# A program of its own for the first feed-forward body of each layer, in a two-layer encoder trunk

## The chip, the cores and the metric

The kernel runs on one core of one Trainium2 chip. The metric is the device time of one execution in microseconds (us); lower is better. Engines are named as in the profile: PE is TensorE (matmuls), PEld its weight loads, DVE VectorE, ACT ScalarE, POOL GpSimd, SP SyncE, which here only issues DMAs.

## What is computed

The input x has 256 tokens of 2048 float32 features. Layer 0 mixes tokens by a gated recurrence and dilated attention, layer 1 by differential attention. After each mixer stands the same feed-forward part (FFN), with D_FF = 5632, and RMS norms around both:

```python
def swiglu(h, w_gate, w_up, w_down):
    return (jax.nn.silu(h @ w_gate) * (h @ w_up)) @ w_down
...
        x = x + rms_norm(m.astype(x.dtype), norm_mix_post[layer])
        h = rms_norm(x, norm_ffn_pre[layer])
        f = swiglu(h, ffn_w_gate[layer], ffn_w_up[layer], ffn_w_down[layer])
        x = x + rms_norm(f.astype(x.dtype), norm_ffn_post[layer])
```

## The kernel before

**Rounded pairs.** Every float32 product is made of three passes on rounded operands: high x high, high x low, low x high. A weight block of 512 rows by 512 columns (1 MB) lands in a buffer by a DMA of SP; ACT rounds it into `w_hi` (L1045), DVE subtracts to make `w_lo` (L1728), and PE multiplies: 12 matmuls of 512 columns for 128 tokens (a unit has 12 or 24). There are four `w_hi` and three `w_lo`, so a block can be rounded only when PE is done with the block four (or three) units back. Tokens are rounded in the same way when they have been transposed: ACT makes `y_hi` (`block_high`, L1254) and DVE `y_lo` (`operand_lo`, L1745).

**The FFN.** D_FF is cut into 11 blocks of 512 columns. The gate and up products of block 0, the *head*, are eight ordinary units (`boundary`, `head_end`); its last is the *last up* unit. Then follow 10 *bodies* per layer. A body computes gate and up of the next block by a Strassen-like scheme: 14 quarter products (`P1A` ... `P7B`), with sums of weights as right operands (`P5`, `P6`, `P7`, `P4`) and sums of token quarters as left operands (`S1A` ... `S4B`), and in between the four *down products* `d0` to `d3` of the block before. A down product takes two token halves, so 24 matmuls. A body has 14 x 12 + 4 x 24 = 264 large matmuls. The tokens of the block before are first turned by eight transposes (`turn`), after `P1B`.

**Sums.** Weight sums are made in the buffers, some by DVE (`form`, L1741, for `P5A`, `P6A`, `P6B`, `P4B`), some by accumulating DMAs that POOL issues (`transfer`, L2257, for `P5B`, `P7A`, `P7B`, `P4A`). The token sums are wanted once per layer, in the first body: `left_total` (DVE, L1757 to L1784), `left_high` (ACT, L1261) and `left_low` (DVE, L1792, L1794) make and round them. They are spread over the end of the head and the first body.

**Order.** Each engine runs its own list, written by hand: `block(body)` once each for ACT, PE and DVE, with branches on `body.first`, and `head_end` for the end of the head. An instruction that waits holds up all behind it on its engine. In the first body the down products need no seed in their banks. SP issues the loads in the order of `LOADS`; those of `EARLY` are issued while the head still runs. There are eight load buffers: `raw0` to `raw2`, `gx`, `queries`, `gq` (which also holds the gain of the post norm, `POST_GAIN`), and the two halves of `xs`, which are spilled to memory (L886) during the bodies and loaded again after them (L892). `place_loads` gives each load the buffer that comes free first.

Of the kernel before, what the change touches and what calls it, by code (L numbers as in the profile page):

```python
# [53 lines left out]
POST_GAIN = 5  # L54
# [51 lines left out]
FORMS_AHEAD = FORMS[:0]  # L106
# [51 lines left out]
def loads_of(body):  # L158

    return tuple(name for name in LOADS if not (body.first and name in EARLY))  # L160

# [20 lines left out]
class Plan:  # L182
# [157 lines left out]
def head_end(slots, body):  # L340
# [14 lines left out]
    tasks = half(gate, 0) + [Task("early_load", src=body, what=EARLY[2])] + [total(name) for name in TOTALS[:3]]  # L355
    tasks += high_ahead(gate.u - 1, gate) + low_ahead(gate.u - 1, gate) + [left(name) for name in HEAD_LEFT[0]]
    tasks += half(gate, 1) + gate.post + half(up, 0) + [total(TOTALS[3]), Task("spill", 2 * body.layer + 1, slot=up)]
    tasks += high_ahead(gate.u, up) + half(up, 1) + up.post + low_ahead(gate.u, up)
    tasks += [Task("form", src=body, what=name) for name in FORMS_AHEAD] + [left(name) for name in HEAD_LEFT[1]]
# [36 lines left out]
def boundary(b, before, after):  # L396
# [19 lines left out]
    tasks += [hi(u + 11), lo(u + 10), turn(3, 1), lo(u + 11), square(0, 0), hi(u + 12)] + half(a4, 1)  # L416
# [98 lines left out]
def make_plan():  # L515
    plan, before = Plan(), None
    for layer in range(2):
# [14 lines left out]
        plan.head_units.append([slot.u for slot in head])  # L532
        plan.bodies += NF - 1
# [46 lines left out]
def place_loads(plan):  # L580
# [43 lines left out]
def trunk(nc, x, norm_mix_pre, norm_mix_post, norm_ffn_pre, norm_ffn_post,  # L624
# [9 lines left out]
    with ExitStack() as ctx:  # L634
# [225 lines left out]
        def _(sp):  # L860
# [93 lines left out]
            def load_slot(slot):  # L954
# [5 lines left out]
                else:  # L960
                    load(slot.u, src)

            def task_of(task):
                if task.kind == "tile_unit" or task.kind == "half" and task.t == 0 and task.passes[0] == 0:
                    load_slot(task.slot)
                elif task.kind == "early_load":
                    if task.what == EARLY[0]:
                        sp.wait_ge(s_done, plan.heads_of[task.src.layer])
                    elif task.what == EARLY[2]:
                        counts = plan.y_counts[2 * task.src.layer + 1]  # L970
                        sp.wait_ge(yg_pool, counts["pool"])
                        sp.wait_ge(yg_dve, counts["dve"])
# [40 lines left out]
        def _(act):  # L1013
# [299 lines left out]
            def block(body):  # L1313
# [8 lines left out]
                if not body.first:  # L1322
                    unload(body.prev, 2, 0)
                seed(body, 0, 1)
                if not body.first:
                    unload(body.prev, 2, 1)
# [6 lines left out]
                if body.first:  # L1333
                    left_high("S1B", body.layer)
# [6 lines left out]
                if body.first:  # L1341
                    left_high("S2B", body.layer)
# [4 lines left out]
                if body.first:  # L1347
                    left_high("S4B", body.layer)
                high(body, "P3B")
                if body.first:  # L1350
                    left_high("S3A", body.layer)
                    left_high("S3B", body.layer)
# [23 lines left out]

            act.dma_start(pre[:, :, :], pre_T).then_inc(pre_in, 16)
# [3 lines left out]
            for part in plan.parts:  # L1381
# [4 lines left out]
                for body in part.bodies:  # L1386
                    block(body)
# [7 lines left out]
        def _(pe):  # L1395
# [189 lines left out]
            for part in plan.parts:  # L1585
# [106 lines left out]
                for body in part.bodies:  # L1692
# [6 lines left out]
        def _(dve):  # L1699
# [379 lines left out]
            def block(body):  # L2079
# [4 lines left out]
                if not body.first:  # L2084
                    gated(body.prev, 0)
                if not body.first:
                    gated(body.prev, 1)
                form(body, "P5A")
                low(body, "d0")
                if body.first:  # L2090
                    for name in TOTALS[4:]:
                        left_total(name, body.layer)
# [5 lines left out]
                if body.first:  # L2098
                    left_low("S1B", body.layer)
# [26 lines left out]

            for section in plan.parts:
# [4 lines left out]
                for body in section.bodies:  # L2132
# [175 lines left out]
```

## Time and profile before

| | us |
|---|---|
| median of 3 runs | 2176.39 (2174.54 to 2178.85) |
| the profiled execution, its own time | 2174.88 |
| its span, first to last instruction | 2173.1 |
| PE busy in that span | 2145.7 |
| DVE busy | 1700.2 |
| ACT busy | 1490.0 |

The profiled execution is 1.8 us longer than its span, and 1.5 us below the median of the runs. Mean granted TensorE clock: 0.996 of full speed. All times in the rows are us from the start of the span. The bodies of layer 0 lie between about 423 and 1039, those of layer 1 between about 1525 and 2141.

### The profile page before, as it was taken

The numbers are of one execution on the slowest core, as the hardware profiler recorded it, in microseconds if no ns is written. First come the engines' busy times: TensorE is split into PE (matmuls) and PEld (weight loads), VectorE is DVE, ScalarE is ACT, GpSimd is POOL, SyncE is SP. The second block draws the span as 40 slices with busy tenths as digits, with TensorE's granted clock in tenths as the row PEclk, the third lists the DMA queues.
The fourth block names the chain that finished last, engine by engine and source line by source line (L and its number), as shares of the span: only waits on it lengthen the run. The fifth ranks groups of instructions, "written<-read, shape, count | busy, mean of one in ns | idle before, by whom it ended". The sixth has DMA issues, their size and how long they took to land.

```text
span 2173.1 us, 26552 instructions
## 1 busy us (share of the span) xinstructions
PE 2145.7 (99%) x9771; PEld 1767.7 (81%) x9771; DVE 1700.2 (78%) x1538; ACT 1490.0 (69%) x1774; POOL 228.7 (11%) x274
## 2 busy tenths in 40 slices
PE   9999999999999999999999999999999999999998
PEld 7888888778888888888887787788788888888886
DVE  5577467898988888888755656677998888888886
ACT  6677544777777777777655555547677777777774
POOL 0851000000000000000021001001000000000001
PEclk9999999999999999999999999999999999999999
DMA  9545446789999999998564454557899999999984
GB/s 310 190 154 191 155 137 211 242 261 277 264 265 263 302 288 279 282 288 240 177 213 143 150 171 138 187 171 245 244 281 267 303 284 279 284 287 266 266 258 155
DMA packets 226559, 508.82 MB, mean 234 GB/s; under 512 B 13736, under 2 KB 16384, under 8 KB 214656
## 3 DMA queue, kind: packets, MB, share of 16 engines
q1 hardware_dynamic: 214192, 422.68, 55.1%
q0 software_dynamic: 11520, 83.89, 19.5%
q8 instruction: 79, 1.29, 0.2%
q10 hardware_dynamic: 720, 0.56, 0.1%
q14 instruction: 48, 0.39, 0.0%
HBM read 416.92 MB, written 6.29 MB: 195 GB/s over the span
## 4 chain that ended last, share of the span: by engine, by line
PE 93%; DVE 2%; issue 1%; ACT 1%; DMA 1%; SPq 1%; ACTq 0%; POOLq 0%; POOL 0%; DVEq 0%
PE acc L1438 32%; PE acc L1657 20%; PE sc L1451 20%; PE pv L1451 10%; PE acc L1451 5%; PE tp L1465 2%; PE sc L1551 1%; DVE w_lo L1728 1%; PE pv L1580 1%; PE sc L1547 1%; PE pv L1575 1%; DMA raw<-in_ev_w_in 1%; ACT h_hi L1091 0%; PE sc L1530 0%; PE pv L1530 0%
## 5 line engine op out<-in xcount | busy, mean ns | idle before, releaser
L1728 DVE TENSOR_TENSOR w_lo<-raw,w_hi 128x2048 fp32r<-128x2048 f32 x259 | 592.2, 2293 | 103.2 <-PE acc L1438 41.6
L1045 ACT ACTIVATE w_hi<-raw 128x2048 fp32r<-128x2048 f32 x259 | 495.9, 1916 | 135.8 <-PE acc L1438 43.3
L1438 PE MATMUL acc<-w_hi,h_hi 128*128 128x512 f32 x936 | 260.6, 400 | 3.0 <-ACT h_hi L1015 3.0
L1438 PE MATMUL acc<-w_lo,h_hi 128*128 128x512 f32 x936 | 251.8, 391 | 1.0 <-DVE w_lo L1728 0.7
L1438 PE MATMUL acc<-w_hi,h_lo 128*128 128x512 f32 x936 | 251.2, 390 | 0.1
L1728 DVE TENSOR_TENSOR w_lo<-xs,w_hi 128x2048 fp32r<-128x2048 f32 x92 | 210.2, 2288 | 35.9 <-PE acc L1657 20.4
L1438 PEld LDWEIGHTS acc<-w_lo,h_hi 128*128 128x128 f32 x936 | 175.1, 188 | 39.5 <-DVE w_lo L1728 2.3
L1438 PEld LDWEIGHTS acc<-w_hi,h_lo 128*128 128x128 f32 x936 | 175.4, 188 | 37.5 <-DVE h_lo L1703 0.6
L1438 PEld LDWEIGHTS acc<-w_hi,h_hi 128*128 128x128 f32 x936 | 170.6, 188 | 37.2 <-issue 5.8
L1045 ACT ACTIVATE w_hi<-xs 128x2048 fp32r<-128x2048 f32 x92 | 176.1, 1914 | 22.7 <-DVE xs L1741 6.8
L1311 ACT ACTIVATE yacc<-acc 128x512 f32<-128x512 f32 x160 | 95.3, 596 | 132.5 <-PE acc L1657 132.5
L1657 PE MATMUL acc<-w_hi,y_hi 128*128 128x512 f32 x640 | 173.6, 394 | 7.2 <-ACT y_hi L1254 7.2
L1657 PE MATMUL acc<-w_hi,y_lo 128*128 128x512 f32 x640 | 171.5, 390 | 3.4 <-DVE y_lo L1745 3.4
L1657 PE MATMUL acc<-w_lo,y_hi 128*128 128x512 f32 x640 | 173.3, 393 | 0.0
L1657 PEld LDWEIGHTS acc<-w_hi,y_hi 128*128 128x128 f32 x640 | 121.2, 190 | 33.1 <-ACT w_hi L1045 8.0
L1657 PEld LDWEIGHTS acc<-w_hi,y_lo 128*128 128x128 f32 x640 | 120.3, 188 | 29.5 <-DVE y_lo L1745 4.5
L1657 PEld LDWEIGHTS acc<-w_lo,y_hi 128*128 128x128 f32 x640 | 121.9, 190 | 25.6
L1728 DVE TENSOR_TENSOR w_lo<-gx,w_hi 128x2048 fp32r<-128x2048 f32 x52 | 119.0, 2289 | 24.3 <-PE acc L1657 19.4
L1728 DVE TENSOR_TENSOR w_lo<-queries,w_hi 128x2048 fp32r<-128x2048 f32 x52 | 119.0, 2288 | 19.0 <-PE acc L1657 13.4
L1728 DVE TENSOR_TENSOR w_lo<-gq,w_hi 128x2048 fp32r<-128x2048 f32 x46 | 105.3, 2288 | 16.0 <-PE acc L1657 10.2
L1045 ACT ACTIVATE w_hi<-queries 128x2048 fp32r<-128x2048 f32 x52 | 99.7, 1917 | 21.8 <-DVE queries L1741 7.7
L1045 ACT ACTIVATE w_hi<-gx 128x2048 fp32r<-128x2048 f32 x52 | 99.7, 1917 | 18.9 <-DVE gx L1741 6.8
(293 smaller groups left out, 3624.8 us busy)
## 6 DMA issues: line engine op xcount, KB each, us to landing
raw<-in_od_w_in SPq DMA_DIRECT2D x48, 1024.0 KB, 5.1
raw<-in_ffn_w_gate SPq DMA_DIRECT2D x38, 1024.0 KB, 11.2
raw<-in_ffn_w_up SPq DMA_DIRECT2D x38, 1024.0 KB, 9.0
raw<-in_ev_w_in SPq DMA_DIRECT2D x37, 1024.0 KB, 5.4
raw<-in_ffn_w_down SPq DMA_DIRECT2D x36, 1024.0 KB, 7.6
xs<-in_ffn_w_down SPq DMA_DIRECT2D x28, 1024.0 KB, 7.4
xs<-in_ffn_w_up SPq DMA_DIRECT2D x28, 1024.0 KB, 7.6
raw<-xs POOLq DMA_DIRECT2D x18, 1024.0 KB, 13.4
```

The costliest lines, as they stand in the source:

```text
L1045: act.activation(w_hi[u % HI][:, :, :], raw[place.buf][:, :, :], ACT.Copy).then_inc(hi_done, 1)
L1311: act.activation(yacc[:, t, j * KC:(j + 1) * KC], down_banks[k], ACT.Copy).then_inc(drained[k], 1)
L1438: mm = pe.matmul(acc[n % 2][t][:, :], operand(lhs, a, k, t), w[:, k, :], start=first and k == 0 and j == 0, stop=last and k == KT - 1 and ...
L1451: mm = pe.matmul(bank, a[:, k, :], w[:, k, :], start=start and k == 0 and j == 0, stop=stop and k == KT - 1 and j == 2, skip_group_check=c ...
L1465: ins = pe.transpose(dst, src, ident[:, :])
L1547: mm = pe.matmul(sc[:, t, :], q[:, kt, t * P:(t + 1) * P], k[:, kt, task.i % 2, :], start=True, stop=True)
L1551: mm = pe.matmul(sc[:, :, :].rearrange("p m t -> p (m t)"), q[:, kt, t * P:(t + 1) * P], k[:, kt, :, :].rearrange("p m t -> p (m t)"), sta ...
L1575: mm = pe.matmul(pv[:, 0, t * HD:(t + 1) * HD], probT[:, j, t * P:(t + 1) * P], v[:, j, task.i * HD:(task.i + 1) * HD], start=j == 0, stop ...
L1580: mm = pe.matmul(pv[:, 0, 0:CV], flat_pt[:, j * P:(j + 1) * P], v[:, j, hd * CV:(hd + 1) * CV], start=j == 0, stop=j == 1)
L1657: mm = pe.matmul(down_banks[k], a[:, kt, t * P:(t + 1) * P], w[:, kt, :], start=body.first and i == 0 and kt == 0, stop=i == 2 and kt == K ...
L1728: dve.tensor_tensor(w_lo[u % LO][:, :, :], raw[plan.place[u].buf][:, :, :], w_hi[u % HI][:, :, :].bitcast(F32), ALU.subtract).then_inc(lo_ ...
```

## The change

The first body of each layer gets lists of its own, `first_block`, on ACT, PE and DVE, and the branches on `body.first` leave `block`. In it:

- ACT rounds the turned tokens (`block_high`) ahead of the weight sum of `P5A`; DVE rounds the first half of them (`block_low`) ahead of forming that sum;
- `d3` stands after `P5B` on PE, where it stood after `P2A`; `d2` stays last;
- the rounding of `S2A` and `S4A` goes from the head into the body, the totals `S1A` and `S3A` go a little earlier in the head, and the totals of the B half are spread out;
- `form(P4B)` goes from after `P6A` to after `P2A`, and the two `upper_part` sums go from before `P4A` to before `d2`;
- the first body's loads have their own order, with `u0` ahead of `d1` and `u1`, and `d3` ahead of `g1`; four are early. The last up weight lands in `gq`, and `u2`, `g0` in the `raw` buffers; the wait for the post gain's users goes with `gq`;
- in the head DVE makes `w_lo` of `P1A` ahead of the gate-up product (`up.post`).

```diff
+FIRST_ENTRIES = ("P1B", "P1A", "d0", "P5A", "d1", "P5B", "d3", "P6A", "P6B", "P3B",
+                 "P7A", "P7B", "P3A", "P2A", "P4A", "P2B", "P4B", "d2")
...
-EARLY = LOADS[:3]
+FIRST_LOADS = ("d0", "g2", "u2", "g0", "u0", "d1", "u1", "u3", "d3", "g1", "g3", "d2")
+EARLY = FIRST_LOADS[:4]
...
-LEFT = ("S1A", "S2A", "S4A", "S1B", "S2B", "S4B", "S3A", "S3B")
+LEFT = ("S1A", "S1B", "S2A", "S4A", "S2B", "S4B", "S3A", "S3B")
...
-HEAD_LEFT = (LEFT[:1], LEFT[1:3])
+HEAD_LEFT = LEFT[:1]
...
-    tasks = half(gate, 0) + [Task("early_load", src=body, what=EARLY[2])] + [total(name) for name in TOTALS[:3]]
...
-    tasks += half(gate, 1) + gate.post + half(up, 0) + [total(TOTALS[3]), Task("spill", 2 * body.layer + 1, slot=up)]
-    tasks += high_ahead(gate.u, up) + half(up, 1) + up.post + low_ahead(gate.u, up)
...
+    tasks = half(gate, 0) + [total(TOTALS[2])]
+    tasks += high_ahead(gate.u - 1, gate) + low_ahead(gate.u - 1, gate) + [left(name) for name in HEAD_LEFT]
+    tasks += half(gate, 1) + gate.post + half(up, 0) + [Task("early_load", src=body, what=name) for name in EARLY[2:]] + [total(TOTALS[3]), Task("spill", 2 * body.layer + 1, slot=up)]
+    tasks += high_ahead(gate.u, up) + half(up, 1) + low_ahead(gate.u, up) + up.post
...
+                take(task.slot.u, (POST_GAIN,) if task.slot.u in plan.last_ups else range(RAW), (("lo", task.slot.u + 1, task.slot.u),))
```

ACT's list begins so:

```diff
+            def first_block(body):
+
+                block_high(body, 0)
+                block_high(body, 1)
+                high(body, "P5A")
+                left_high("S1B", body.layer)
+                high(body, "d1")
+                unload(body, 0, 0)
+                high(body, "P5B")
+                unload(body, 0, 1)
+                copy(body, "P1")
+                left_high("S2A", body.layer)
+                left_high("S4A", body.layer)
+                high(body, "d3")
+                high(body, "P6A")
...
```

PE's, of which the rest is the order of `FIRST_ENTRIES`:

```diff
+                def first_block(body):
+
+                    quarter_product(body, "P1B")
+                    turn(body, 0)
+                    turn(body, 1)
+                    quarter_product(body, "P1A")
+                    down(body, 0)
+                    quarter_product(body, "P5A")
+                    down(body, 1)
+                    quarter_product(body, "P5B")
+                    down(body, 3)
+                    quarter_product(body, "P6A")
...
```

And DVE's:

```diff
+            def first_block(body):
+
+                low(body, "d0")
+                block_low(body, 0)
+                form(body, "P5A")
+                block_low(body, 1)
+                left_total("S1B", body.layer)
+                low(body, "P5A")
+                low(body, "d1")
+                left_low("S1B", body.layer)
+                low(body, "P5B")
+                form(body, "P6A")
+                low(body, "d3")
+                form(body, "P6B")
...
```

How the lists move is shown for layer 0; layer 1 is alike.

**ACT, from the silu of the head into the first body.** `w_hi2<-gx` is `d0`, `w_hi3<-raw1` the summed weight of `P5A`, `y_hi<-tp0` and `y_hi<-tp1` the turned tokens; `y_hi<-probT` and `lefts0<-rgx` are `S2A` and `S4A`. Before:

```order
L1045 ACTIVATE w_hi2<-gx 128x2048
L1261 ACTIVATE y_hi<-probT 128x4x128
L1261 ACTIVATE lefts0<-rgx 128x512
L1045 ACTIVATE w_hi3<-raw1 128x2048
L1254 ACTIVATE y_hi<-tp0 128x4x128
L1254 ACTIVATE y_hi<-tp1 128x4x128
```

In the changed kernel:

```order
L1051 ACTIVATE w_hi2<-gx 128x2048
L1260 ACTIVATE y_hi<-tp0 128x4x128
L1260 ACTIVATE y_hi<-tp1 128x4x128
L1051 ACTIVATE w_hi3<-raw1 128x2048
L1267 ACTIVATE lefts1<-yacc 128x512
```

The tokens now come right after the weight of `d0`, and the weight of `P5A` behind them.

**DVE, the same place.** `tok` is the gate-up product, `raw1<-raw1,...` the forming of `P5A`'s sum, `y_lo<-tp0` and `y_lo<-tp1` the turned tokens. Before, right after the two `tok` rows:

```order
L1728 TENSOR_TENSOR w_lo2<-raw1,w_hi1 128x2048
L1792 SCALAR_TENSOR_TENSOR y_lo<-probT,y_hi 128x4x128
L1794 TENSOR_TENSOR lefts0<-rgx,lefts0 128x512
L1741 TENSOR_TENSOR raw1<-raw1,raw0 128x2048
L1728 TENSOR_TENSOR w_lo0<-gx,w_hi2 128x2048
L1778 TENSOR_TENSOR yacc<-yacc 128x512
L1780 TENSOR_TENSOR yacc<-yacc 128x512
L1782 TENSOR_TENSOR yacc<-yacc 128x512
L1784 TENSOR_TENSOR yacc<-yacc 128x512
L1728 TENSOR_TENSOR w_lo1<-raw1,w_hi3 128x2048
L1745 TENSOR_TENSOR y_lo<-tp0,y_hi 128x4x128
L1745 TENSOR_TENSOR y_lo<-tp1,y_hi 128x4x128
```

In the changed kernel, up to `w_lo` of `d3` (`w_lo1<-gx`):

```order
L2110 SCALAR_TENSOR_TENSOR tok<-acc11,small,stage 128x512
L1791 TENSOR_TENSOR w_lo0<-gx,w_hi2 128x2048
L1808 TENSOR_TENSOR y_lo<-tp0,y_hi 128x4x128
L1804 TENSOR_TENSOR raw1<-raw1,raw2 128x2048
L1808 TENSOR_TENSOR y_lo<-tp1,y_hi 128x4x128
L1841 TENSOR_TENSOR yacc<-yacc 128x512
L1791 TENSOR_TENSOR w_lo1<-raw1,w_hi3 128x2048
L1791 TENSOR_TENSOR w_lo2<-gq,w_hi0 128x2048
L1857 TENSOR_TENSOR lefts1<-yacc,lefts1 128x512
L1791 TENSOR_TENSOR w_lo0<-queries,w_hi1 128x2048
L1804 TENSOR_TENSOR raw1<-raw1,xs 128x2048
L1791 TENSOR_TENSOR w_lo1<-gx,w_hi2 128x2048
```

`y_lo` of the first half stands ahead of `P5A`'s sum, and `w_lo` of `d3` comes as the sixth long pass after it.

**SP, the loads around the spill** (`out_0<-xs`). Before, `d3` is the load `raw0<-in_ffn_w_down`, behind both other loads that wait for DVE:

```order
L886 DMA out_0<-xs 128x2048 x2
L898 DMA raw1<-in_ffn_w_gate 128x4x512
L898 DMA raw2<-in_ffn_w_up 128x4x512
L898 DMA raw0<-in_ffn_w_up 128x4x512
L898 DMA xs<-in_ffn_w_down 128x4x512
L898 DMA xs<-in_ffn_w_up 128x4x512
L898 DMA gx<-in_ffn_w_gate 128x4x512
L898 DMA xs<-in_ffn_w_gate 128x4x512
L898 DMA raw0<-in_ffn_w_down 128x4x512
```

In the changed kernel `d3` is `gx<-in_ffn_w_down`, free once `w_lo` of `d0` is made:

```order
L904 DMA raw1<-in_ffn_w_gate 128x4x512
L892 DMA out_0<-xs 128x2048 x2
L904 DMA raw2<-in_ffn_w_up 128x4x512
L904 DMA gq<-in_ffn_w_down 128x4x512
L904 DMA xs<-in_ffn_w_up 128x4x512 x2
L904 DMA gx<-in_ffn_w_down 128x4x512
L904 DMA gq<-in_ffn_w_gate 128x4x512
L904 DMA gx<-in_ffn_w_gate 128x4x512
```

One load, `g0`, went ahead of the spill, and `d3` went ahead of `g1` and `g3`.

## Rows read from the trace of the kernel before

**Rows 1.** The page: busy time, share of the span, instructions of an engine.

```profile
PE 2145.7 (99%) x9771; PEld 1767.7 (81%) x9771; DVE 1700.2 (78%) x1538; ACT 1490.0 (69%) x1774; POOL 228.7 (11%) x274
```

**Rows 2.** Waits of PE: us in total, times, longest.

```profile
PE acc L1657 <- ACT y_hi L1254: 7.2, 2, 3.7
PE acc L1657 <- DVE y_lo L1745: 3.4, 2, 1.8
```

**Rows 3.** PE in order of time, layer 0's first body: start, us, what [idle before <-releaser].

```profile
423.23 1.07 PE L1451 MATMUL sc<-w_hi,h_hi 128*128 128x512 f32 x4
...
426.75 1.17 PE L1451 MATMUL sc<-w_hi,h_hi 128*128 128x512 f32 x4
...
433.24 2.04 PE L1657 MATMUL acc<-w_hi,y_hi 128*128 128x512 f32 x4 [3.51 <-ACT y_hi L1254]
...
438.50 1.19 PE L1657 MATMUL acc<-w_hi,y_lo 128*128 128x512 f32 x4 [1.77 <-DVE y_lo L1745]
...
443.87 1.08 PE L1451 MATMUL pv<-w_hi,y_hi 128*128 128x512 f32 x4
...
492.84 1.07 PE L1451 MATMUL sc<-w_hi,h_hi 128*128 128x512 f32 x4
...
553.58 1.07 PE L1451 MATMUL sc<-w_hi,h_hi 128*128 128x512 f32 x4
```

**Rows 4.** The same view, layer 1's first body.

```profile
1528.59 1.17 PE L1451 MATMUL sc<-w_hi,h_hi 128*128 128x512 f32 x4
...
1544.35 1.07 PE L1451 MATMUL pv<-w_hi,y_hi 128*128 128x512 f32 x4
```

**Rows 5.** Stretches: us, PE, PEld, DVE, ACT, POOL busy, granted clock, DMA share, GB/s.

```profile
434.00:436.00 2.00, 2.00 (x7) 1.52 (x6) 1.93 (x4) 2.00 (x3) 0.84 (x1) 0.50 1.05 209
```

**Rows 6.** ACT in order of time.

```profile
406.68 1.92 ACT L1045 ACTIVATE w_hi<-raw 128x2048 fp32r<-128x2048 f32 x1 [3.77 <-DMA raw<-in_ffn_w_up]
...
430.70 1.91 ACT L1045 ACTIVATE w_hi<-raw 128x2048 fp32r<-128x2048 f32 x1 [5.96 <-DVE raw L1741]
...
496.20 1.09 ACT L1254 ACTIVATE y_hi<-tp 128x512 fp32r<-128x512 f32 x2 [0.27 <-PE tp L1465]
```

**Rows 7.** DVE in order of time.

```profile
423.66 1.40 DVE L2047 SCALAR_TENSOR_TENSOR tok<-acc,small,stage 128x512 f32<-128x512 f32 x2
424.98 2.28 DVE L1728 TENSOR_TENSOR w_lo<-raw,w_hi 128x2048 fp32r<-128x2048 f32 x1
427.18 0.68 DVE L1792 SCALAR_TENSOR_TENSOR y_lo<-probT,y_hi 128x512 fp32r<-128x512 f32 x1
427.78 0.68 DVE L1794 TENSOR_TENSOR lefts<-rgx,lefts 128x512 fp32r<-128x512 f32 x1
428.38 2.28 DVE L1741 TENSOR_TENSOR raw<-raw 128x2048 f32<-128x2048 f32 x1
```

**Rows 8.** DMA issues, six stretches: KB, us from issue to landing.

```profile
raw<-in_ffn_w_down SPq DMA_DIRECT2D x1, 1024.0 KB, 5.1
gx<-in_ffn_w_gate SPq DMA_DIRECT2D x1, 1024.0 KB, 15.8
gq<-in_ffn_w_gate SPq DMA_DIRECT2D x1, 1024.0 KB, 16.2
gx<-in_ffn_w_gate SPq DMA_DIRECT2D x1, 1024.0 KB, 14.5
xs<-in_ffn_w_up SPq DMA_DIRECT2D x1, 1024.0 KB, 17.7
queries<-gq POOLq DMA_DIRECT2D x1, 1024.0 KB, 11.1
```

**Rows 9.** POOL and SP in order of time: transfer P5B; gain and reload of layer 1.

```profile
422.15 1.06 POOL L2257 DMA_DIRECT2D queries<-gq  x1 [4.51 <-DVE w_lo L1728]
...
2128.89 3.05 SPq L892 DMA_DIRECT2D xs<-out  x2
...
2146.22 1.29 POOL L2161 TENSOR_TENSOR yacc<-yacc,gq 128x512 f32<-128x512 f32 x1 [46.98 <-ACT junk L1061]
```

**Rows 10.** DMA queues from 420 to 425: packets, MB, share of 16 engines.

```profile
q1 hardware_dynamic: 974, 1.93, 104.7%
```

More of the change, by code:

```diff
@@ L158, in loads_of @@
 def loads_of(body):
-    return tuple(name for name in LOADS if not (body.first and name in EARLY))
+    return FIRST_LOADS[len(EARLY):] if body.first else LOADS
 class Part:
@@ L1320, in high_next @@
                         hi(u)
-                if not body.first:
-                    unload(body.prev, 2, 0)
+                unload(body.prev, 2, 0)
                 seed(body, 0, 1)
-                if not body.first:
-                    unload(body.prev, 2, 1)
+                unload(body.prev, 2, 1)
                 high(body, "P5A")
@@ L1385, in _ @@
                     continue
-                for body in part.bodies:
+                first_block(part.bodies[0])
+                for body in part.bodies[1:]:
                     block(body)
@@ L2082, in low_next @@
                     lo(body.base + len(ENTRIES) + ENTRIES.index(name))
[L2084 to L2087, printed above, removed]
+                gated(body.prev, 0)
+                gated(body.prev, 1)
                 form(body, "P5A")
                 low(body, "d0")
-                if body.first:
-                    for name in TOTALS[4:]:
-                        left_total(name, body.layer)
                 low(body, "P5A")
@@ L2125, in block @@
                 low_next("P1A")
+            def first_block(body):
[11 more added lines that the diff above has]
+                form(body, "P6B")
+                left_low("S2A", body.layer)
+                left_low("S4A", body.layer)
+                left_total("S3B", body.layer)
+                left_total("S2B", body.layer)
+                low(body, "P6A")
+                left_total("S4B", body.layer)
+                left_low("S2B", body.layer)
+                low(body, "P6B")
+                left_low("S4B", body.layer)
+                low(body, "P3B")
+                left_low("S3A", body.layer)
+                low(body, "P7A")
+                left_low("S3B", body.layer)
+                low(body, "P7B")
+                low(body, "P3A")
+                low(body, "P2A")
+                form(body, "P4B")
+                low(body, "P4A")
+                low(body, "P2B")
+                low(body, "P4B")
+                upper_part(body, 1)
+                upper_part(body, 0)
+                low(body, "d2")
+                low(body.next, "P1B")
+                low(body.next, "P1A")
             for section in plan.parts:
@@ L2131, in _ @@
                     continue
-                for body in section.bodies:
+                first_block(section.bodies[0])
+                for body in section.bodies[1:]:
                     block(body)
```

81 lines of the change are left out of this document (51 added, 30 removed).

## The prediction

> **What bounds the kernel now.** I read the page first. PE is busy for 2145.7 of 2173.1 us [rows 1], so an edit that changes no matmul can only win back where PE stands or runs slowly. The list of PE's waits says where: its two longest entries are pairs, one wait for each layer, `y_hi` 7.2 and `y_lo` 3.4 us [rows 2]. Both are the turned tokens of `d0` in the first body. So I read PE in order of time there. In layer 0 the last matmul before `d0` is over at about 429.7, PE stands 3.51 us for `y_hi`, and three passes later 1.77 us for `y_lo` [rows 3]. The idle time is not all: between the two waits the granted clock is 0.50, which is 1.2 GHz, right after PE had stood [rows 5].
>
> The whole loss is best taken as a difference. The second body, 22 dozen large matmuls and the turn, takes 553.58 - 492.84 = 60.74 us. `P1B` and the turn take 426.75 - 423.23 = 3.52 of it, so a dozen takes (60.74 - 3.52) / 21 = 2.725 us [rows 3]. `P1A` and `d0` are three dozen, 8.17 us, but `P5A` begins 443.87 - 426.75 = 17.12 us after `P1A`: **8.95 us lost**. In layer 1 it is 1544.35 - 1528.59 - 8.17 = **7.59 us** [rows 4]. Check: the first body takes 492.84 - 423.23 = 69.61 us, 8.87 more than the second [rows 3]. In all 16.5 us, 0.76% of the time; I find no other stall in the bodies.
>
> Why are the tokens late? ACT has the weight of `P5A` ahead of them, and waits 5.96 us for the sum that DVE forms [rows 6]; DVE gets to that sum at 428.38, behind `w_lo` of `P1A`, `S2A` and `S4A` [rows 7]. No load is late there, it is the order of two lists.
>
> **The change, part by part.**
>
> *Tokens first: minus 16.5 us.* In the second body ACT has only to wait for the transposes: its pair of 1.09 us begins at 496.20, when `P1A` would begin at 492.84 + 3.52 = 496.36 [rows 3, 6]. Laid on the first body, that is 426.59, with the first half done at about 427.15 and the second at 427.7. DVE is free by then: the gate-up pair, which needs the last half of the head (423.23), ends by 424.0, one long pass of 2.20 us (424.98 to 427.18, [rows 7]) makes `w_lo` of `d0` by 426.2. `y_lo` of half 0 then is there at 427.8, and that of half 1, behind the sum for `P5A`, at 427.8 + 2.2 + 0.6 = 430.6. PE wants the first at 426.75 + 2.725 = 429.5 and the second at 434.0. Both waits go, and the slow clock with them.
>
> *The head: 0.* `w_lo` of `P1A` goes ahead of the gate-up product. Its price, 2.2 us, is covered: DVE reached the gate-up product at 423.66 and the other pass at 424.98 [rows 7], and PE takes neither before `P1B` is over at 425.95. If the cover were gone, PE would wait for the gate-up product, at most 2.2 us a layer. The last up weight is issued earlier, so ACT's wait of 3.77 us for it [rows 6] goes; nothing on PE hung on that.
>
> *`d3` after `P5B`, and the sums moved.* The same 264 matmuls, so 0 on PE by itself. But the first body held 9 us of room for DVE that is now gone, so I count DVE's list. From 427.15 to the end of `w_lo` of `P4A` there are 16 long passes (12 roundings, 4 sums) of 2.20 and 13 short ones of 0.60 us (427.18 to 427.78 to 428.38, [rows 7]), so 43.0 us. Add 0.75 where DVE must wait until ACT (1.92 us, [rows 6]) has rounded the sum just formed, less two short passes, and 0.2 for sums that depend on each other: 471.1. PE comes to `P4A` after 16 dozen, and to its second pass 0.91 later: 426.75 + 43.6 + 0.9 = 471.25. DVE arrives with 0.1 us in hand: with none. **From here on each microsecond that DVE waits in the first half of this body is one of PE.** Its own error (0.12 more for each short pass would be 1.6 us) goes into the range.
>
> *`d3`'s load: plus 1.8 us a layer, the open size.* It goes into `gx`, free at 426.2, so it is issued 426.2. DVE reaches `w_lo` of `d3` after 5 long and 4 short passes and the 0.75: 427.15 + 11.0 + 2.4 + 0.75 = 441.3, and wants `w_hi`, 1.92 us of ACT, by then. So the load must land by 439.4, 13.2 us after its issue. Before, this load took 5.1 us, in its old place. But the new place is among POOL's accumulating transfers, and the loads `g3` and `g1` that were issued among them took 15.8, 16.2 and, in layer 1, 14.5 us; the slowest near, `u3`, 17.7 [rows 8]. The bounds are thus 5.1 us, no wait, and 17.7, a wait of 4.5. I take 15, nearest to the three loads with the same neighbours: a wait of 1.8 us, 3.6 for both layers.
>
> *The other loads: 0.* `P5B`'s transfer is issued no later than before (422.15, [rows 9]), and landed 11.1 us after, at 433.3 [rows 8]; ACT wants it at 434.3, d1's and the token passes being ahead. If it came at 435.5 instead, DVE would wait 1 us more. `u0` is issued ahead of `d1` and wanted at 427.8, as before.
>
> *After the bodies: 0.* With the new buffers, the gain of the post norm comes free one pair of blocks later, when `xs` does, about 2128.9 in layer 1, and is wanted at 2146.2 [rows 9]. Even 17 us would just do.
>
> **The sum.** 16.5 - 3.6 = 12.9 us. From the profiled execution's 2174.9 that makes 2162.0, and from the median, 1.5 us above it, **2163.5 us**. Each layer's first body would take about 62.5 us.
>
> **The rivals.**
>
> *`d3` is in time.* Then nothing is given back: 2176.4 - 16.5 = 2159.9 us. For it: the other half of the loads issued there takes less, and `P7A`'s transfer is now issued 4 us after `d3`'s load, so it may not be ahead of it. Against: no load with three transfers around it had under 14.5 us in the first body. What POOL's queue and SP's do to each other shows from 420 to 425: a transfer had been issued at 422.15 [rows 9], and only SP's queue moved bytes, 1.93 MB [rows 10]. So what is at hand seems to be drained before the other gets its turn. The Trainium skill ("DMA: Bandwidth & Descriptors", Queues, rings and completion order) has each DMA engine alternate between its queues packet by packet. By that rule the load would have its turns among `P5B`'s and `P7A`'s packets and land in time, and the sum would be this rival's; the row from 420 to 425 does not agree with it.
>
> *The new wait is as long as the old (no change).* `d3` lands some 20 us after its issue, as `P5B`'s transfer slips too: DVE waits 7 us, PE loses 7.2, twice: 2174 to 2176. No load in the rows takes so long.
>
> *`d3` starves and the clock falls (slower).* Place: PE at the first pass of `d3`, 426.75 + 7 x 2.725 = 445.8. If its load needed 24 us, until 450.2, `w_hi` would be there at 452.1: DVE waits 10.8 us, and PE stands 6.3 us at `d3`. The 3.5 us of idle before cost clock as well: what layer 0 lost above its idle was 8.95 - 3.51 - 1.77 = 3.7 us. So 10.8 + 3.7 = 14.5 a layer, 29 in all, less 16.5: 2189 us. It turns slower than before at about 21 us of landing. The Trainium skill ("TensorE: Matmul & The Clock Gate", Part 1) calls the lower rate the default that activity releases, and says that idle gaps bring it back; the row at 434 agrees, 0.50 after 3.5 us of standing. Against this rival: 21 us is beyond every load in the rows.
>
> **How the numbers follow.** Forecast, landing between 13.2 and 17.7 us, so 0 to 4.5 us a layer: 0.52. In time: 0.30. Landing later but still a gain over 0.2%: 0.07. As long as before: 0.06. Slower: 0.05. A measurement of this kernel can tell about 0.2%, 4.4 us, from no change. So faster 0.89, same 0.06, slower 0.05. The range goes from 2159.9 less 1 us for the spread of the runs, to 2176.4 - 16.5 + 9.0 = 2168.9: 2158.9 to 2169.
>
> **What would show it.** Right: no wait for `y_hi` or `y_lo` at the first product of `d0`, `P5A` 8.2 us after `P1A`, no clock of 0.50 there, first bodies of 61 to 64 us, and PE's small waits all on `w_lo`, from `P6A` on, behind an idle ACT before `w_hi` of `d3` that a DMA of `in_ffn_w_down` ends. Wrong: if `P5A` comes later than 436 in layer 0, or if PE waits for `w_hi` of `d3` itself, or if DVE's list has gaps elsewhere, for `P5B` or `P7A`. If there is no wait at all on `w_lo`, the first rival holds.

## The result, and the profile after

The changed kernel takes **2158.68 us** (median of 4 runs, 2158.61 to 2159.99) beside 2175.47 for the kernel before in the same session (4 runs, 2174.22 to 2178.85): ratio 0.9922, 95% interval 0.9905 to 0.9939. Its span is 2156.8 us, 16.3 less than before. The forecast was 2163.5 us with a range from 2158.9 to 2169; the result lies just below it, at the first rival, "`d3` is in time" (2159.9).

PE's time in the page, beside [rows 1]:

```profile
PE 2141.2 (99%) x9771; PEld 1765.4 (82%) x9771; DVE 1698.2 (79%) x1538; ACT 1489.6 (69%) x1774; POOL 230.7 (11%) x274
```

PE's waits after the change, the whole list (us in total, times, longest); the two pairs of [rows 2] are gone, and the list has none on `w_lo`:

```profile
PE acc L1477 <- ACT h_hi L1021: 2.6, 1, 2.6
PE acc L1439 <- POOL gq L2330: 1.5, 1, 1.5
PE acc L1477 <- ACT y_hi L1260: 0.8, 2, 0.4
PE tp L1504 <- DVE h_lo L1808: 0.2, 1, 0.2
```

PE in order of time, layer 0's first body, and the two turns of layer 1 that enclose its first body (answers to [rows 3, 4]):

```profile
422.46 1.07 PE L1490 MATMUL sc<-w_hi,h_hi 128*128 128x512 f32 x4
...
425.19 1.04 PE L1504 MATMUL tp<-ident,tok 128*128 128x128 f32 x8
425.98 1.17 PE L1490 MATMUL sc<-w_hi,h_hi 128*128 128x512 f32 x4
...
428.80 1.07 PE L1696 MATMUL acc<-w_hi,y_hi 128*128 128x512 f32 x4
...
434.24 1.07 PE L1490 MATMUL pv<-w_hi,y_hi 128*128 128x512 f32 x4
...
469.60 1.07 PE L1490 MATMUL sc<-w_hi,h_hi 128*128 128x512 f32 x4
470.77 1.20 PE L1490 MATMUL sc<-w_lo,h_hi 128*128 128x512 f32 x4
...
486.35 1.03 PE L1504 MATMUL tp<-ident,tok 128*128 128x128 f32 x8
...
1518.59 1.03 PE L1504 MATMUL tp<-ident,tok 128*128 128x128 f32 x8
...
1579.74 1.03 PE L1504 MATMUL tp<-ident,tok 128*128 128x128 f32 x8
```

`P5A` begins 8.26 us after `P1A`, where it took 17.12. I measure a first body from its turn (the eight transposes, `tp<-ident,tok ... x8`) to the next body's: before 69.61 and 68.23 us (turns at 425.96 and 495.57, 1527.80 and 1596.03), now 486.35 - 425.19 = 61.16 and 61.15. So **8.45 us are won in layer 0 and 7.08 in layer 1**. Between the bodies nothing moved: from the turn that closes layer 0's first body to the one that opens layer 1's it is 1032.23 us before and 1032.24 now, and from the last turn to the end 577.07 and 577.06. The other 0.77 us of the 16.3 lie ahead of the first turn, and I don't count them as the change's: in the profiles of the changed kernel and of those below that differ from it only later, this turn begins anywhere between 423.47 and 425.80, and in `only_tokens`, whose head is that of the kernel before, at 423.89.

The stretch that had clock 0.50 in [rows 5] (us, PE, PEld, DVE, ACT, POOL busy, granted clock, DMA share, GB/s):

```profile
434.00:436.00 2.00, 2.00 (x10) 1.67 (x9) 2.00 (x2) 2.00 (x3) 0.00 (x0) 1.00 1.04 218
```

DVE and ACT in order of time:

```profile
426.45 0.69 DVE L1808 TENSOR_TENSOR y_lo<-tp,y_hi 128x512 fp32r<-128x512 f32 x1 [0.84 <-ACT y_hi L1260]
...
431.33 2.29 DVE L1791 TENSOR_TENSOR w_lo<-raw,w_hi 128x2048 fp32r<-128x2048 f32 x1 [0.78 <-ACT w_hi L1051]
...
440.87 2.29 DVE L1791 TENSOR_TENSOR w_lo<-gx,w_hi 128x2048 fp32r<-128x2048 f32 x1
...
468.44 2.28 DVE L1791 TENSOR_TENSOR w_lo<-raw,w_hi 128x2048 fp32r<-128x2048 f32 x1
```

```profile
425.82 1.09 ACT L1260 ACTIVATE y_hi<-tp 128x512 fp32r<-128x512 f32 x2 [6.11 <-PE tp L1504]
...
437.84 1.91 ACT L1051 ACTIVATE w_hi<-gx 128x2048 fp32r<-128x2048 f32 x1
```

Two rows carry the answer. ACT begins `w_hi` of `d3` at 437.84 with no wait for the load. And DVE's `w_lo` of `P4A` ends at 470.72, where PE would have come to its second pass at 469.60 + 0.91 = 470.51: it starts 0.26 us late, the only stall that I find in this body.

SP, POOL (the transfers of `P5B` and `P7A`) and the landing of `d3`'s load in layer 0 (landing row: KB, us from issue):

```profile
425.64 0.37 SPq L904 DMA_DIRECT2D gx<-in_ffn_w_down  x1
```

```profile
417.15 1.06 POOL L2347 DMA_DIRECT2D queries<-raw  x1 [0.25 <-issue]
430.09 0.86 POOL L2347 DMA_DIRECT2D raw<-xs  x1 [11.87 <-DMA xs<-in_ffn_w_up]
```

```profile
gx<-in_ffn_w_down SPq DMA_DIRECT2D x1, 1024.0 KB, 9.7
```

The load landed at 435.3, 2.5 us before ACT wanted it; in layer 1 it took 10.6 us. The transfer of `P5B` had been issued at 417.15, 5 us earlier than before, and landed at 428.2, when the load was already on its way; that of `P7A` was issued 4.5 us behind the load, and in layer 1 6.0 us behind it.

### The profile page after: what moved, and what is told of

The parts are those of the page before. It is cut to its first block, busy times and chain, and to the rows that moved or that the text cites. A ratio compares the mean times of both kernels' runs of the same rounds, so it can differ in the third digit from the quotient of the medians.

```text
span 2156.8 us, 26554 instructions
## 1 busy us (share of the span) xinstructions
PE 2141.2 (99%) x9771; PEld 1765.4 (82%) x9771; DVE 1698.2 (79%) x1538; ACT 1489.6 (69%) x1774; POOL 230.7 (11%) x274
## 4 chain that ended last, share of the span: by engine, by line
PE 95%; DVE 2%; issue 1%; ACT 1%; DMA 1%; SPq 0%; ACTq 0%; POOLq 0%; POOL 0%; DVEq 0%
PE acc L1477 34%; PE acc L1696 20%; PE sc L1490 20%; PE pv L1490 10%; PE acc L1490 5%; PE tp L1504 3%; PE sc L1590 1%; DVE w_lo L1791 1%; PE pv L1619 1%; PE sc L1586 1%; PE pv L1614 1%; DMA raw<-in_ev_w_in 0%; PE sc L1569 0%; PE pv L1569 0%; ACT h_hi L1097 0%
## 5 line engine op out<-in xcount | busy, mean ns | idle before, releaser
L1791 DVE TENSOR_TENSOR w_lo<-raw,w_hi 128x2048 fp32r<-128x2048 f32 x263 | 601.6, 2293 | 100.2 <-PE acc L1477 41.5
L1051 ACT ACTIVATE w_hi<-raw 128x2048 fp32r<-128x2048 f32 x263 | 503.7, 1916 | 120.4 <-PE acc L1477 45.6
L1791 DVE TENSOR_TENSOR w_lo<-xs,w_hi 128x2048 fp32r<-128x2048 f32 x88 | 201.2, 2288 | 31.3 <-PE acc L1696 20.4
L1051 ACT ACTIVATE w_hi<-xs 128x2048 fp32r<-128x2048 f32 x88 | 168.5, 1915 | 23.9 <-PE acc L1490 8.1
L1791 DVE TENSOR_TENSOR w_lo<-gq,w_hi 128x2048 fp32r<-128x2048 f32 x54 | 123.5, 2288 | 24.4 <-PE acc L1696 19.6
L1791 DVE TENSOR_TENSOR w_lo<-queries,w_hi 128x2048 fp32r<-128x2048 f32 x50 | 114.4, 2287 | 15.5 <-PE acc L1696 10.2
L1051 ACT ACTIVATE w_hi<-gq 128x2048 fp32r<-128x2048 f32 x54 | 103.5, 1917 | 23.6 <-DVE gq L1804 11.6
L1791 DVE TENSOR_TENSOR w_lo<-gx,w_hi 128x2048 fp32r<-128x2048 f32 x46 | 105.2, 2288 | 15.6 <-PE acc L1696 10.2
L1490 PE MATMUL sc<-w_hi,h_hi 128*128 128x512 f32 x400 | 108.9, 394 | 0.0
```

The lines of the kernel that those rows point to most:

```text
L1051: act.activation(w_hi[u % HI][:, :, :], raw[place.buf][:, :, :], ACT.Copy).then_inc(hi_done, 1)
L1490: mm = pe.matmul(bank, a[:, k, :], w[:, k, :], start=start and k == 0 and j == 0, stop=stop and k == KT - 1 and j == 2, skip_group_check=c ...
L1791: dve.tensor_tensor(w_lo[u % LO][:, :, :], raw[plan.place[u].buf][:, :, :], w_hi[u % HI][:, :, :].bitcast(F32), ALU.subtract).then_inc(lo_ ...
```

## The experiments

The kernel before ran beside each set: 2173.73, 2173.35 and 2172.57 us. The changed kernel's own runs spread by several us in the last set (2156.47 to 2161.04), while its first bodies repeat within 0.02 us in its two profiles, so I compare the time and, from each profile, the first bodies, turn to turn. For the edits of the changed kernel I give the difference from the bodies of `changed`, and in the last three rows from those of `changed_again`:

| kernel | us | ratio to before (95%) | first body, layer 0 | layer 1 |
|---|---|---|---|---|
| before | | | 69.61 | 68.23 |
| changed | 2158.68 | 0.9922 (0.9905 to 0.9939) | 61.16 | 61.15 |
| changed_again | 2158.05 | 0.9930 (0.9915 to 0.9944) | 61.16 | 61.17 |
| tokens_last | 2160.80 | 0.9939 (0.9924 to 0.9954) | 63.04 | 63.02 |
| only_tokens | 2171.17 | 0.9989 (0.9980 to 0.9999) | 67.93 | 67.98 |
| d3_back | 2162.86 | 0.9949 (0.9934 to 0.9964) | 63.77 | 63.76 |
| p4b_early | 2160.07 | 0.9936 (0.9920 to 0.9953) | 62.68 | 62.71 |
| extra_pass | 2161.85 | 0.9945 (0.9930 to 0.9960) | 63.47 | 63.47 |
| late_form | 2157.27 | 0.9924 (0.9908 to 0.9941) | 61.13 | 61.14 |
| late_hi | 2165.33 | 0.9972 (0.9959 to 0.9985) | 69.01 | 61.13 |
| late_lo | 2174.83 | 1.0007 (0.9998 to 1.0016) | 68.70 | 69.92 |
| head_back | 2159.82 | 0.9937 (0.9920 to 0.9954) | 62.42 | 62.41 |
| loads_back | 2158.02 | 0.9928 (0.9913 to 0.9943) | 61.44 | 61.58 |
| p4b_last | 2157.19 | 0.9925 (0.9910 to 0.9939) | 60.79 | 60.79 |

Two theories stood against each other. A: the stall was the order of the tokens, the rest of the change is worth 0, as my sum had it. B: the stall had given DVE the time that it needs, and only the other parts of the change replace it. A second question was what holds a load.

### The order of the tokens, alone and undone

In the kernel before, for the first body (the other bodies stay):

```diff
+                    block_high(body, 0)      # ACT, ahead of high(body, "P5A")
+                    block_high(body, 1)
...
+                    low(body, "d0")          # DVE
+                    block_low(body, 0)
+                    form(body, "P5A")
+                    block_low(body, 1)
+                    for name in TOTALS[4:]:
+                        left_total(name, body.layer)
+                    low(body, "P5A")
```

> The kernel before with only the order of the tokens changed in the first body: ACT rounds them ahead of the weight of `P5A`, DVE takes `w_lo` of `d0`, the first token half, the sum of `P5A`, the second half. `d3`, `form(P4B)`, the left sums and the loads stay as before. Theory A, which the prediction's own sum says (tokens first: minus 16.5, the rest 0 or a loss): 2159 us. Theory B (the room that the stall gave DVE is needed, and only the moved `d3` and the spread sums replace it): DVE has 13 long passes of 2.2 and 11 short of 0.6 us from 428.4 to the end of `w_lo` of `P7B`, 464.3 with the wait for ACT; PE without a stall wants it at 457.7. So PE loses 6.6 of the 8.95 us that it gains in layer 0, and of the 7.59 in layer 1: 3.3 us in all, about 2172 us, with PE's waits spread over `w_lo` of `P5A` to `P7B`.

Measured: first bodies of 67.93 and 67.98 us, 1.68 and 0.25 shorter than before, together **1.9 of the 15.5 us** (2171.17 us, ratio 0.9989). Theory B, and even less than its 3.3. The longest entry of PE's waits in this kernel (both layers), and the DVE row of `w_lo` of `P7B` in layer 0:

```profile
PE pv L1455 <- DVE w_lo L1732: 5.2, 4, 2.4
```

```profile
459.81 2.28 DVE L1732 TENSOR_TENSOR w_lo<-gq,w_hi 128x2048 fp32r<-128x2048 f32 x1
```

The waits for the tokens are gone, those for `w_lo` of weights have come. DVE ends that pass 462.09 - 423.89 = 38.2 us after the turn; the count of 24 passes had said 464.3 - 425.96 = 38.3. One of the waits, 2.37 us at `P5A`, hangs on my leaving the four totals ahead of its `w_lo`. Spread totals without the rest were not tried; but from 423.0 to the end of that pass the profile lists no gap of DVE, so spreading them would shift this wait and not shorten DVE's list.

The other way round, in the changed kernel:

```diff
-                block_high(body, 0)
-                block_high(body, 1)
                 high(body, "P5A")
+                block_high(body, 0)
+                block_high(body, 1)
...
                 low(body, "d0")
-                block_low(body, 0)
                 form(body, "P5A")
-                block_low(body, 1)
                 left_total("S1B", body.layer)
                 low(body, "P5A")
+                block_low(body, 0)
+                block_low(body, 1)
```

> The changed kernel with only the order of the tokens undone: ACT rounds the summed weight of `P5A` ahead of the turned tokens, DVE forms and rounds it ahead of both token passes; `d3`, the left sums and the loads stay as changed. Theory (the stall before `d0`'s products was this order): DVE ends the sum at 427.9, ACT its `w_hi` at 429.8 and the tokens at 430.4, where PE wants them at 428.8: 1.6 us of standing, and the third pass 0.5 us for `y_lo`, 2.1 us a layer. So 2158.7 + 4 = 2163 us if the clock stays, up to 2170 if it falls to 1.2 GHz behind the stand as it did before the change (3.7 us more in layer 0). Rival (the gain came from what was moved out of the head and from `d3`, not from this order): no wait for `y_hi`, 2159 us.

Measured: 1.88 and 1.87 us a layer. PE's waits at `d0`, both layers, are 2.9 and 0.5 us in all, where they were 7.2 and 3.4 [rows 2]:

```profile
PE acc L1696 <- ACT y_hi L1260: 2.9, 2, 1.4
...
PE acc L1696 <- DVE y_lo L1808: 0.5, 2, 0.3
```

The granted clock stays 1.00 behind a stand of 1.43 us; it had been 0.50 behind 3.51 [rows 5]. So the order of the tokens is a part of the stall, but most of it had gone already: here DVE begins `P5A`'s sum 0.3 us after the turn (424.18 - 423.84), before the change 2.4 us after it (428.38 - 425.96). What lies ahead of the sum had changed: `S2A` and `S4A` left their place there, and `w_lo` of `P1A` is made while DVE would wait for the second half of the gate-up product. The share of each was not tested here.

### What keeps the gain: room on DVE

`d3` back after `P2A`, on PE, ACT, DVE and among the loads:

```diff
-FIRST_ENTRIES = ("P1B", "P1A", "d0", "P5A", "d1", "P5B", "d3", "P6A", "P6B", "P3B",
-                 "P7A", "P7B", "P3A", "P2A", "P4A", "P2B", "P4B", "d2")
+FIRST_ENTRIES = ("P1B", "P1A", "d0", "P5A", "d1", "P5B", "P6A", "P6B", "P3B",
+                 "P7A", "P7B", "P3A", "P2A", "d3", "P4A", "P2B", "P4B", "d2")
```

> The changed kernel with `d3` (its matmuls, its roundings, its load) back after `P2A`; the tokens stay first. Theory B: PE reaches `P6A` 5.45 us earlier (two dozen matmuls) and DVE only 2.2 us earlier, so the slack of 0.45 to 0.7 us that DVE's `w_lo` has from `P6B` to `P7B` becomes minus 2.6 to 2.8: PE waits 2.8 us by `P7B`, and the 0.26 us at `P4A` goes: 2.5 us a layer, 2163.8 us. Theory A (the same 264 matmuls, no wait): 2158.7 us.

Measured: 2.61 us a layer. The only waits of PE that the profile lists in layer 0's first body are on `w_lo` of `P6A` and `P6B`:

```profile
447.48 1.19 PE L1490 MATMUL sc<-w_lo,y_hi 128*128 128x512 f32 x4 [1.75 <-DVE w_lo L1791]
...
450.88 1.20 PE L1490 MATMUL sc<-w_lo,lefts 128*128 128x512 f32 x4 [0.39 <-DVE w_lo L1791]
```

`d3` costs DVE one pass of 2.2 us and gives PE two dozen matmuls, 5.45 us: moved forward it is 3.25 us of room for DVE ahead of `P6A`.

`P4B`'s sum ahead of `w_lo` of `P3B`, which is its place in the kernel before (there it follows `w_lo` of `P6B`, not of `P6A`):

```diff
                 left_low("S4B", body.layer)
+                form(body, "P4B")
                 low(body, "P3B")
...
                 low(body, "P2A")
-                form(body, "P4B")
                 low(body, "P4A")
```

> The changed kernel with only the sum of `P4B` formed ahead of `w_lo` of `P3B` instead of after `P2A`. If DVE is the engine that sets PE's pace there with 0.45 us in hand at `P7B`, 2.2 us more ahead of it make PE wait 1.75 us, and the stall of 0.26 us at `P4A` goes: 1.5 us a layer, 2161.7 us. If DVE has more room than the slack at `P7B` says: 2158.7 us.

Measured: 1.52 and 1.56 us, and in each layer one wait, on `w_lo` of `P3B`.

A pass added to DVE's list:

```diff
-                low(body, "d3")
+                low_twice(body.u["d3"])
```

> The changed kernel, where DVE makes `w_lo` of `d3` twice in the first bodies (the second pass waits for the first and writes the same values). If a microsecond of DVE there is one of PE: 2.3 us more, of which PE has at `P4A` already 0.26 us too little: 2.3 us a layer, 2163.3 us, with PE's waits on `w_lo` from `P6A` on. If DVE has room that its list does not show: 2158.7 us.

Measured: 2.31 and 2.32 us in the two layers: a microsecond of DVE is one of PE there.

The head:

```diff
-    tasks += high_ahead(gate.u, up) + half(up, 1) + low_ahead(gate.u, up) + up.post
+    tasks += high_ahead(gate.u, up) + half(up, 1) + up.post + low_ahead(gate.u, up)
```

> The changed kernel with the head's gate-up product ahead of `w_lo` of `P1A` again. If the head is worth nothing, as forecast: the time of the changed kernel, 2157 us, within 0.5. If the order is needed, because DVE now comes 0.8 us idle to `y_lo` and every pass ahead of it is on the path: up to 1.3 us a layer, 2159.6 us.

Measured: 1.26 and 1.24 us a layer, the rival's value. `w_lo` of `P1A` now follows the product, and everything behind it comes 1.26 us later. First DVE of this kernel, whose turn begins at 423.63, then `y_lo` of `changed_again`, whose turn begins at 423.65:

```profile
421.78 2.28 DVE L1791 TENSOR_TENSOR w_lo<-raw,w_hi 128x2048 fp32r<-128x2048 f32 x1
...
426.18 0.68 DVE L1808 TENSOR_TENSOR y_lo<-tp,y_hi 128x512 fp32r<-128x512 f32 x1
```

```profile
424.92 0.69 DVE L1808 TENSOR_TENSOR y_lo<-tp,y_hi 128x512 fp32r<-128x512 f32 x1 [0.84 <-ACT y_hi L1260]
```

The early loads as before (`EARLY = FIRST_LOADS[:3]`, `u2` in `gq`, the last up weight in a `raw` buffer, `g0` behind the spill):

> The changed kernel with the buffers of the early loads as before (the last up weight in a `raw` buffer, `u2` in `gq`, `g0` loaded behind the spill); `d3`'s load stays in `gx` ahead of `g1`. Forecast in the prediction: these loads are worth 0, so 2157 us. Rival (the order of the loads is what let `u1`, and behind it `P7A`'s transfer, come after `d3`'s load, or `g0` come in time for the sum of `P5A`): with `g0` behind the spill its load lands some us later, and `u0`'s too, and PE waits at `P5A` or `d3`: 2160 us or more.

Measured: 2158.02 us, no difference that the runs can tell; the first bodies are 0.28 and 0.41 us longer; in layer 0 `y_lo` comes 0.3 us later after the turn.

The remaining stall:

```diff
-                form(body, "P4B")
                 low(body, "P4A")
+                form(body, "P4B")
                 low(body, "P2B")
```

> The changed kernel with the sum of `P4B` formed after `w_lo` of `P4A` instead of ahead of it. It takes the 2.2 us pass away from ahead of the only place where PE still waits in the first body (0.26 us at `P4A`), and PE wants `P4B` 5.4 us later: 2156.4 us if both layers gain what the first loses against an even pace (0.3 to 0.4 us each), and not slower than the changed kernel. Rival: the sum comes late for `w_hi` and `w_lo` of `P4B` and the wait moves there, 2157 us or more.

Measured: the stall at `P4A` is gone and the first bodies take 60.79 us, 0.05 more than the second body's 60.74 before. That is 0.4 us a layer; the runs (2157.19 against 2158.05, with intervals that overlap) can't tell it. I would keep this order, for what the trace shows.

> The changed kernel itself, as the mark for the other runs: 2157 us (the kernel before has run at 2173.5 with the experiments so far, and the ratio was 0.9922). `d3`'s load lands within 9.7 us in layer 0 and about 10.6 in layer 1, and PE has no wait for `y_hi` or `y_lo` at `d0`.

Measured: 2158.05 us, no waits at `d0`, `d3`'s load landing after 9.4 and 11.1 us; the mark for the last set.

### What holds a load

One wait is added before `d3`'s load in the first bodies. Each of the three runs has one of these lines:

```diff
+                if body.first and name == "d3":
+                    sp.wait_ge(form_done, body.form["P5A"])      # late_form
+                    sp.wait_ge(hi_done, body.u["P5A"] + 1)       # late_hi
+                    sp.wait_ge(lo_done, body.u["P5A"] + 1)       # late_lo
```

> The changed kernel; `d3`'s load in the first bodies waits besides for the forming of `P5A`, so it is issued at about 428.7 instead of 425.6, still ahead of `P7A`'s transfer (430.1). Theory (a load is served at once as long as no transfer issued before it is still at work; what is issued behind it holds it little): it lands 9 to 10.5 us after its issue, 438 to 439.2, and DVE wants `w_hi` at 440.87, so landing by 438.96: a wait of 0 to 0.3 us, 2158.7 to 2159.3 us. Rival (transfers that overlap hold it, as I predicted): 15 us, landing 443.7, 4.7 us a layer, 2168 us.

> The same with the load behind `w_hi` of `P5A`: issued at about 431.3, 1.2 us behind `P7A`'s transfer and ahead of `P7B`'s (432.8). Theory (behind a transfer it waits until that is drained): landing after 14 to 16 us, 445.3 to 447.3, so `w_hi` at 447.2 to 449.2 where DVE wants it at 440.87: 6.4 to 8.4 us a layer, 2171.5 to 2175.5 us. Rival (the time to landing is 9.7 us wherever it is issued here): 441.0, a wait of 2.1 us, 2162.9 us.

> The same with the load behind `w_lo` of `P5A`: issued at about 433.6, behind both transfers. Theory: landing after 15 to 18 us, 448.6 to 451.6, `w_hi` at 450.5 to 453.5: DVE waits 9.7 to 12.7 us, PE stands 5.4 to 8.4 us at `d3`, and the clock falls as before the change (3.7 us more in layer 0): 13 to 16 us a layer, 2185 to 2191 us, slower than the kernel before. Rival (9.7 us wherever it is issued): 443.3, `w_hi` 445.2, a wait of 4.3 us, 2167.4 us, and no clock lost.

`late_form`, layer 0: issued 4.19 us after the turn (423.68) instead of 0.45, still 0.9 us ahead of `P7A`'s transfer, and landed after 6.5 us instead of 9.7, at 434.4. Nothing is lost (61.13 us). When the changed kernel issued the load, at 425.64, two things were still under way: an earlier load of SP, until 430.1, and the transfer of `P5B`, until 428.2. (From 425.5 to 427 the transfers moved 0.26 MB there and the loads 0.07.) I take the two together for the rest of the 9.7 us; that was not tested. SP, the landing, and POOL of `late_form`:

```profile
427.87 0.37 SPq L904 DMA_DIRECT2D gx<-in_ffn_w_down  x1
```

```profile
gx<-in_ffn_w_down SPq DMA_DIRECT2D x1, 1024.0 KB, 6.5
```

```profile
428.78 0.86 POOL L2349 DMA_DIRECT2D raw<-xs  x1 [12.06 <-DMA xs<-in_ffn_w_up]
```

`late_hi` has both cases in one program. In layer 0 the load is issued 0.86 us behind the transfer, in layer 1 0.44 us ahead of it. SP and POOL in order of time, and the two landings:

```profile
430.11 0.37 SPq L904 DMA_DIRECT2D gx<-in_ffn_w_down  x1
...
1531.38 0.37 SPq L904 DMA_DIRECT2D gx<-in_ffn_w_down  x1
```

```profile
gx<-in_ffn_w_down SPq DMA_DIRECT2D x1, 1024.0 KB, 15.4
...
gx<-in_ffn_w_down SPq DMA_DIRECT2D x1, 1024.0 KB, 7.5
```

```profile
429.25 0.86 POOL L2349 DMA_DIRECT2D raw<-xs  x1 [12.23 <-DMA xs<-in_ffn_w_up]
...
1531.82 0.88 POOL L2349 DMA_DIRECT2D raw<-xs  x1 [13.67 <-DMA xs<-in_ffn_w_up]
```

**15.4 us behind the transfer, 7.5 ahead of it.** The bytes show why. DMA queues of `late_hi`, from 430.5 to 434 and from 1532 to 1535.5 (packets, MB, share of 16 engines):

```profile
q0 software_dynamic: 80, 0.66, 97.4%
q1 hardware_dynamic: 6, 0.01, 0.8%
```

```profile
q1 hardware_dynamic: 388, 0.78, 82.9%
```

In layer 0 the transfer (the software queue) has nearly everything at first: the load, issued at 430.11, moves almost nothing until 434. In layer 1 the load has everything, though it is issued only 0.44 us ahead of the transfer. (The layers also differ in the next transfer: it follows the load after 1.7 us in layer 0 and after 3.0 in layer 1.) The 2165.33 us are those of one late layer; I had expected both to be late, 2171.5 to 2175.5 us. Six of its eight runs lie within 2164.8 to 2165.8, the other two took 2172.6 and 2174.5, near `late_lo`'s time; that in these the load was second in layer 1 too would fit, but they were not profiled.

In `late_lo` the load is behind the transfer in both layers: it took 12.8 and 14.0 us. In layer 0 it landed at 445.3, where `late_hi` has 445.5, although it was issued 2.4 us later; why is not shown. The whole gain is gone (ratio 1.0007), but the body grew by 7.6 and 8.8 us and not by the 13 to 16 that I had expected. PE and DVE in `late_hi`, layer 0, and the clock behind the stand:

```profile
447.54 1.50 PE L1698 MATMUL acc<-w_hi,y_hi 128*128 128x512 f32 x4 [3.47 <-ACT w_hi L1053]
449.87 2.08 PE L1698 MATMUL acc<-w_lo,y_hi 128*128 128x512 f32 x4 [0.82 <-DVE w_lo L1793]
```

```profile
447.52 2.29 DVE L1793 TENSOR_TENSOR w_lo<-gx,w_hi 128x2048 fp32r<-128x2048 f32 x1 [7.78 <-ACT w_hi L1053]
```

```profile
449.00:451.00 2.00, 1.18 (x4) 0.94 (x4) 2.00 (x2) 0.77 (x2) 0.00 (x0) 0.50 0.05 8
```

DVE's wait of 7.78 us is the price: the body grew by 69.01 - 61.13 = 7.88. In `late_lo` DVE waited 7.46 and 8.64 us, for the 7.6 and 8.8. PE stood for some 4.6 us in `late_hi` (3.47, 0.82, and 0.29 at `P4A`) and lost the rest to the clock of 0.50, but that rest isn't paid on top: it is inside DVE's delay, which would have kept PE waiting for as long.

## Why the prediction was wrong, and where it was right

- **"`d3`'s load: plus 1.8 us a layer" is the step that failed.** I took 15 us to landing; it was 9.7 and 10.6, under the 13.2 that DVE allowed, so nothing was given back, where the sum had 3.6 us. I had called the loads of 15.8 and 14.5 us those "with the same neighbours". They were not: in the kernel before, SP issued them 1.7 and 1.6 us *behind* a transfer. These are the rows of POOL and SP:

```profile
431.21 0.86 POOL L2257 DMA_DIRECT2D raw<-raw  x1 [8.00 <-issue]
1533.35 0.88 POOL L2257 DMA_DIRECT2D raw<-raw  x1 [8.15 <-issue]
```

```profile
432.89 0.37 SPq L898 DMA_DIRECT2D gx<-in_ffn_w_gate  x1
1534.98 0.37 SPq L898 DMA_DIRECT2D gx<-in_ffn_w_gate  x1
```

  The third of the loads, the one of 16.2 us, stands in the second body, and it too was issued 1.6 us behind a transfer (495.72 and 494.08). The load of `d3` is issued 4.5 and 6.0 us ahead of `P7A`'s. With the order reversed it took 15.4, 12.8 and 14.0 us. The size was right for the wrong side of an issue, and the argument that I had listed for the rival decided.
- **The rest of the miss.** Between the two profiled executions 16.3 us were won and not 12.9: 3.6 for this load and 0.8 ahead of the first turn, less 1.0 that the two bodies fell short of 16.5. The 1.5 us that I added for the median did not come: the changed kernel's profiled execution (2158.62) is at its median.
- **"So what is at hand seems to be drained before the other gets its turn"** was half the picture. At the start one queue can have the engines to itself, as layer 0 and layer 1 of `late_hi` show. Later the packets can go about one for one: in `late_hi` it is 46 to 45 from 434 to 436, where the load of `d3` at last gets its turns, and from 421 to 426 these are the rows.

```profile
q0 software_dynamic: 114, 0.92, 87.9%
q1 hardware_dynamic: 120, 0.25, 14.6%
```

  The Trainium skill ("DMA: Bandwidth & Descriptors", Queues, rings and completion order) has each engine alternate between queues packet by packet; these rows agree. But a packet of the transfer has some 8 KB and one of the load 2 (0.92 MB in 114, 0.25 MB in 120), so the load gets a fifth of the bytes. The conclusion that I drew from the rule, a load in time among transfers, fails in `late_hi`.
- **"Tokens first: minus 16.5 us"** was right as the gain of the whole change, 15.5 measured and 0.4 a layer left against the second body's 60.74, but not as the gain of that edit: alone it gives 1.9 us. Undone one at a time in the changed kernel, the parts cost, for both layers, tokens 3.8, `d3`'s place 5.2, `P4B`'s sum 3.1, the head 2.5 us. My sum entered the last three at 0; they are what keeps the gain. That this term still came out was not the tokens' doing: I had counted DVE's list as a whole and found that it just fits.
- **"The head: 0"** is right for what it costs, wrong for what it is worth: 1.26 us a layer, because DVE's list behind it has nothing in hand.
- **DVE's list, "ready 471.1 ... 0.1 us in hand"**, was off by 0.4 us: `w_lo` of `P4A` came 0.2 us late. That every microsecond of DVE there is one of PE was shown by `extra_pass` (2.2 us added, 2.3 lost) and by `late_hi`.
- **"`P5B`'s transfer is issued no later than before"**: it was issued 5 us earlier and landed at 428.2, 5 us sooner than before, though 2.5 us after `d3`'s load was issued.
- **"After the bodies: 0"** held, 577.07 and 577.06 us.
- **The rival "as long as before"** (0.06) names a real place: `late_lo` gets there with a landing of 12.8 and 14.0 us, since the load is issued 8 us later, counted from the turn. **"`d3` starves and the clock falls"** was mis-built: it added 3.7 us of clock to DVE's delay of 10.8, and `late_hi` shows the clock's loss inside the delay. The lower rate of 0.50 did follow a stand of 3.47 us, as in [rows 3, 5]. And the 3.7 us of layer 0 were not those of one stand: the clock fell a second time there, behind the 1.77 us for `y_lo`, which I had overlooked:

```profile
440.00:442.00 2.00, 2.00 (x6) 1.52 (x6) 2.00 (x2) 0.33 (x1) 0.00 (x0) 0.50 1.16 293
```

  In layer 1 it stayed at 1.00 behind the same wait of 1.61 us. That fits the 1.4 us by which layer 0's first body was the longer one (69.61 and 68.23).

## What to carry to other kernels

A stall on the bounding engine is also room for the engines that feed it: before its length is booked as a gain, count the list of the next engine over the whole stretch, and see which edits make room there. Here an early down product, one rounding for two dozen matmuls, was worth more than the reordering that removed the stall by name. For a load beside accumulating transfers, read on which side of the transfer's issue it stands and how much an earlier transfer has left to move, not only how many are around.

## What the runs showed of the hardware

The size of the effect of issue order was not expected: 1 MB landed 7.5 us after an issue 0.44 us ahead of a transfer, and 15.4 us after one 0.86 us behind it, in the two layers of one program. How the engines choose which queue starts stays open; only the outcome is shown. A second measure is of the clock. It stayed at 1.00 behind stands of PE of 1.43 us (`tokens_last`) and 1.61 us (the kernel before, layer 1); it was 0.50 or 0.51 behind stands of 1.77 us (the kernel before, layer 0, 440 to 442), 2.37 us (`only_tokens`, the same stretch), 3.47 and 3.51 us.
